# Which projection of the next group runs in the third and fourth chunk of a Mamba-2 scan

**Profile.** The page is one execution under the profiler, slowest core; times in us unless marked ns, Lnnn a source line. Parts: engine busy times, 40 slices in busy tenths (PEclk is TensorE's granted clock), DMA queues, the critical chain, the costliest instruction groups (busy, mean ns, idle before and its releaser), DMA issues.

```text
span 1536.3 us, 14503 instructions
## 1 busy us (share of the span) xinstructions
PE 1234.1 (80%) x4659; PEld 648.7 (42%) x4659; DVE 643.7 (42%) x1338; ACT 360.4 (23%) x901; POOL 190.5 (12%) x273
## 2 busy tenths in 40 slices
PE   4899989989989589863977955978969993696891
PEld 2455655656556434332323422433444442332340
DVE  1347567567567632043221214267534323221123
ACT  1234334334334300010211102112154421111110
POOL 1003223233132310000000010000000000100002
PEclk9899999999999589985998987988979996798896
DMA  9630971641630855144899746000090009499935
GB/s 342 216 109 19 337 250 52 212 167 59 212 123 21 342 203 195 67 171 175 344 422 422 316 156 232 1 1 0 1 274 1 1 21 364 167 391 421 422 161 193
DMA packets 100520, 291.14 MB, mean 190 GB/s; under 512 B 16800, under 2 KB 49872, under 8 KB 84192
## 3 DMA queue, kind: packets, MB, share of 16 engines
q1 hardware_dynamic: 76160, 241.32, 41.8%
q10 hardware_dynamic: 18240, 26.91, 5.1%
q0 software_dynamic: 6048, 22.02, 3.9%
HBM read 270.24 MB, written 27.85 MB: 194 GB/s over the span
## 4 chain that ended last, share of the span: by engine, by line
PE 46%; issue 24%; DMA 7%; DVE 7%; POOL 4%; ACT 3%; DVEq 3%; POOLq 2%; SPq 2%; ACTq 2%
PE bank L635 38%; DMA wts<-in_moe_w 4%; DVE wts L1481 1%; DMA work<-in_ada_w 1%; POOL work L560 1%; POOLq L559 1%; SPq L395 1%; ACTq L1305 1%; DVE work L1481 1%; PE bank L890 1%; PE bank L1074 1%; POOL work L625 1%; ACT xn L1432 1%; POOL work L614 1%; DVEq L1496 1%
## 5 line engine op out<-in xcount | busy, mean ns | idle before, releaser
L635 PE MATMUL bank<-wts 128*128 128x512 f32 (+1 forms) x1280 | 471.4, 525 | 4.7 <-DVE work L1481 4.7
L635 PE MATMUL bank<-wts,work 128*64 128x512 f32 (+1 forms) x1120 | 381.0, 618 | 35.0 <-DMA wts<-in_moe_w 15.1
L635 PEld LDWEIGHTS bank<-wts 128*128 128x128 f32 x1280 | 248.0, 197 | 204.8 <-issue 186.7
L635 PEld LDWEIGHTS bank<-wts,work 128*64 128x64 f32 (+1 forms) x1120 | 147.9, 168 | 249.2 <-issue 235.4
L1153 ACT ACTIVATE work<-bank 128x512 f32<-128x512 f32 (+1 forms) x120 | 62.8, 539 | 260.9 <-PE bank L635 206.8
L1481 DVE SCALAR_TENSOR_TENSOR work<-work,bank 128x256 f32<-128x256 f32 x58 | 24.3, 420 | 224.0 <-ACT work L1334 217.3
L635 PE MATMUL bank<-work 128*64 128x512 f32 (+2 forms) x304 | 101.5, 589 | 17.3 <-DVEq L1783 15.6
L1481 DVE SCALAR_TENSOR_TENSOR work<-work 128x512 f32<-128x512 f32 (+5 forms) x129 | 99.6, 772 | 22.1 <-ACT work L1212 8.9
L1481 DVE SCALAR_TENSOR_TENSOR wts<-wts,cond 128x1024 f32<-128x1024 f32 x68 | 88.1, 1296 | 4.2
L1334 ACT ACTIVATE work<-bank 128x256 f32<-128x256 f32 x26 | 10.0, 384 | 270.3 <-PE bank L635 270.3
L663 PE MATMUL bank<-ident,xn 128*128 128x128 f32 x128 | 27.0, 374 | 53.9 <-DVE xn L1512 37.6
(11 more groups left out here) (203 smaller groups left out, 1252.9 us busy)
## 6 DMA issues: line engine op xcount, KB each, us to landing
wts<-in_moe_w SPq DMA_DIRECT2D x90, 1024.0 KB, 21.7
wts<-in_ada_w SPq DMA_DIRECT2D x10, 4096.0 KB, 13.8
work<-in_moe_w SPq DMA_DIRECT2D x24, 1024.0 KB, 21.3
wts<-in_ssd_w_in SPq DMA_DIRECT2D x16, 1024.0 KB, 10.1
slot_rows<-work ACTq DMA_DIRECT2D x26, 512.0 KB, 7.8
xn<-in_moe_w SPq DMA_DIRECT2D x12, 1024.0 KB, 21.6
wts<-in_ssd_w_in SPq DMA_DIRECT2D x16, 512.0 KB, 13.6
work<-running_sums ACTq DMA_DIRECT2D x32, 256.0 KB, 3.3
```

The lines of the kernel that those rows point to most:

```text
L635: return pe.matmul(out, lhsT, rhs, start=(k == 0), stop=(k == n - 1))
```

**Starting point.**

- time, median of 3 runs: 1537.65 us (1535.99 to 1544.04)
- the profiled execution: time: 1538.15 us
- its span in the trace: 1536.3 us
- mean granted TensorE clock: 0.89 of full speed
- PE busy: 1234.1 us, 80% of the span
- DVE, ACT, POOL busy: 643.7, 360.4, 190.5 us
- scan, from its first transposes to the first product of the output projection: 97 to 547 us of the span

**Computes.**

```python
def ssd_mixer(h, w_in, conv_w, conv_b, dt_bias, a_log, d_skip, norm_w, w_out):
    proj = h @ w_in
    z = proj[..., :SSD_D_INNER]
    xbc = proj[..., SSD_D_INNER:SSD_D_INNER + SSD_CONV_DIM]
    dt = proj[..., SSD_D_INNER + SSD_CONV_DIM:]
    xbc = jax.nn.silu(causal_depthwise_conv(xbc, conv_w, conv_b))
    ...
    y = ssd_chunked_scan(xs * dt[..., None], dt * A, Bm, Cm)
    y = y + xs * d_skip.reshape(G, J, 1)
    y = y * jax.nn.silu(z).reshape(b, l, G, J, P)
    y = rms_norm(y.reshape(b, l, G, J * P)) * norm_w.reshape(G, J * P)
    return y.reshape(b, l, SSD_D_INNER) @ w_out
```

**Modification.** It moves work between chunks and adds none:

- PE: the fourth `project_x` (j = 3) runs at the end of the third chunk, in the place of the third `project_z`. In the fourth chunk two `project_z` run (j = 2 in the place of `project_x`, j = 3 at the end as before).
- `ada_total` runs in the fourth chunk of its own group, after the first of the two `project_z`, and no longer in the next group's first chunk.
- DVE: the `ada_sum` slices run in the first, second and third chunk (3 + 3 + 2). In the fourth chunk `conv` of the fourth x projection and `z_silu` of the third z projection stand ahead of the wait for `pe_y`; `conv_silu`, the fourth `z_silu` and `ada_picked` stand behind it.
- ACT follows: in the fourth chunk `z_tanh` of the third z projection comes right behind `conv_in`, and `conv_tanh` ahead of the square.

The diff:

```diff
@@ -804,16 +804,19 @@
 
                 for j in range(NT):
                     scan_in(g, par, j)
-                    if j == 0 and not first:
-                        pe.wait_ge(sem("d_ps"), g)
-                        ada_total(ada[0][:, 0], GC).then_inc(sem("pe_ad"), 1)
                     if not last:
                         if j == 0:
 
                             pe.wait_ge(sem(f"group_w{1 - par}"), even * 64 + (64 if par == 0 else 128))
-                        project_x(g + 1, 1 - par, j)
+                        if j < NT - 1:
+                            project_x(g + 1, 1 - par, j)
+                        else:
+                            project_z(g + 1, 1 - par, j - 1)
                     elif j == 0:
                         gate(0, (0, 1))
+                    if j == NT - 1:
+                        pe.wait_ge(sem("d_ps"), g + 1)
+                        ada_total(ada[0][:, 0], GC).then_inc(sem("pe_ad"), 1)
                     if j > 0:
                         turn_y(g, j - 1)
                     elif not first:
@@ -821,7 +824,10 @@
                         pe.wait_ge(sem("d_ad"), count("d_ad", g))
                     scan_out(g, par, j)
                     if not last:
-                        project_z(g + 1, 1 - par, j)
+                        if j == NT - 2:
+                            project_x(g + 1, 1 - par, j + 1)
+                        else:
+                            project_z(g + 1, 1 - par, j)
 
             pe.wait_ge(sem("d_ada"), 2)
             group(0, 0, True, False, 0)
@@ -829,8 +835,6 @@
                 group(i * 2 + 1, 1, False, False, i)
                 group(i * 2 + 2, 0, False, False, i + 1)
             group(G - 1, 1, False, True, G // 2 - 1)
-            pe.wait_ge(sem("d_ps"), G)
-            ada_total(ada[0][:, 0], GC).then_inc(sem("pe_ad"), 1)
             turn_y(G - 1, NT - 1)
 
 
@@ -1264,18 +1268,26 @@
                         load_sums(g if j < 2 else g + 1, (j + 2) % NT)
                     if not last:
                         conv_in(g + 1, 1 - par, j)
+                        if j == NT - 1:
+                            z_tanh(g + 1, j - 1)
                     if j > 0:
                         y_out(g, par, j - 1)
                     elif not first:
                         y_out(g - 1, 1 - par, NT - 1)
 
+                    if j == NT - 1 and not last:
+                        conv_tanh(g + 1, j)
                     act.wait_ge(sem("p_y"), count("p_y", m + 1))
                     if due(m):
                         act.wait_ge(sem("pe_yt"), count("pe_yt", m))
                     act.activation(yn, yb, ACT.Square, scale=0.5 * GC ** -0.5, accum_out=yss).then_inc(sem("a_sq"), 1)
                     if not last:
-                        z_tanh(g + 1, j)
-                        conv_tanh(g + 1, j)
+                        if j < NT - 2:
+                            z_tanh(g + 1, j)
+                        if j < NT - 1:
+                            conv_tanh(g + 1, j)
+                        else:
+                            z_tanh(g + 1, j)
                     act.wait_ge(sem("p_rs"), m + 1)
                     act.activation(yn, yb, ACT.Copy, scale=yrs).then_inc(sem("a_yn"), 1)
 
@@ -1643,8 +1655,10 @@
                     dve.drain()
                     dve.wait_ge(sem("a_ex"), count("a_ex", m + 1))
                     dve.tensor_tensor(wmat, decay, rep(cbm, JH), ALU.mult).then_inc(sem("d_w"), 1)
-                    if j == 0 and not first:
-                        ada_picked(g - 1)
+                    if j == NT - 1:
+                        if not last:
+                            conv(g + 1, 1 - par, j)
+                            z_silu(g + 1, 1 - par, j - 1)
 
                     dve.wait_ge(sem("pe_y"), m + 1)
                     if due(m):
@@ -1665,26 +1679,31 @@
                         dve.wait_ge(sem("pe_st"), count("pe_st", g * (NT - 1) + j + 1))
                         dve.tensor_tensor(state, state, bank[7][:, 0:GC], ALU.add).then_inc(sem("d_st"), 1)
                     if not last:
-                        conv(g + 1, 1 - par, j)
-                        z_silu(g + 1, 1 - par, j)
+                        if j < NT - 1:
+                            conv(g + 1, 1 - par, j)
+                        if j < NT - 2:
+                            z_silu(g + 1, 1 - par, j)
                         conv_silu(g + 1, 1 - par, j)
+                        if j == NT - 1:
+                            z_silu(g + 1, 1 - par, j)
                     elif j == 0:
                         gate(0, (0, 1), gatebc0)
 
-                    if j == 1:
+                    if j == 0:
                         dve.wait_ge(sem("ada_in"), g * 16 + 16)
                         ada_sum(ada[0], range(0, 3))
+                    if j == 1:
+                        ada_sum(ada[0], range(3, 6))
                     if j == 2:
-                        ada_sum(ada[0], range(3, 6))
-                    if j == 3:
                         ada_sum(ada[0], range(6, KD)).then_inc(sem("d_ps"), 1)
+                    if j == NT - 1:
+                        ada_picked(g)
 
             group(0, 0, True, False)
             with dve.Fori(0, G // 2 - 1) as i:
                 group(i * 2 + 1, 1, False, False)
                 group(i * 2 + 2, 0, False, False)
             group(G - 1, 1, False, True)
-            ada_picked(G - 1)
 
 
             dve.wait_ge(sem("p_y"), count("p_y", G * NT))
```

**After the run.** Change in run time: -2.5%.

The changed kernel takes 1499.7 us (median of 4 runs, 1497.44 to 1502.5), the kernel before takes 1540.03 us beside it (4 runs, 1535.99 to 1544.04). The ratio is 0.9746, with a 95% interval from 0.9723 to 0.977: 40 us faster. The forecast was 1494.5, with a range from 1488 to 1506.

The account below looks back on a forecast made before the run. The prediction took two PE waits per group border and the slow x projection behind them as the cost. It summed 6 x 6.5 + 4.5 = 43.5 us off 1538.15 to 1494.5 us, range 1488 to 1506.

Parts of the forecast that it names:

- What bounds the border: Border between groups: two PE waits (2.23 and 1.55 us), then an x projection 2.07 us too long at a low clock.
- The stretch: From the third chunk's scan_out to the end of the next group's first x projection: 30.81 us falls to 24.14.
- the wait of 0.4 us before the fourth z projection: In the fourth chunk PE waits some 0.4 us for the third z_silu, between 0 and about 1 us.
- the lower bound: Before the fourth z projection: the wait is 0 if DVE's conv is a little faster than 3.01 us.
- 6.5 us per border: Saving at each of six borders, 6.67 us less about 0.2, with ends of 5.5 and 7.1.
- where 0.2 was counted: Third chunk: wmat comes some tenths later because the second has three full slices; about 0.2 us lost, between 0 and 0.5.
- The last border and group: Border into the group without projections gains 4.5 us (2.0 to 6.8); slices inside that group zero, give or take 2.
- the 2.34 us worked out: Last group's start up to turn_y, at full clock without waits: 0.55 plus half of 3.58 us.
- The late load: Rival: the 4 MB load comes due too soon, 5 us margin; at a 40 us load, 1615 us; chance 0.03.
- The new wait: Rival: fourth z projection waits 1 us longer and the clock falls, 1.0 + 2.07 us per border, 1513 us; chance 0.13.
- Given back behind the scan: Rival: time-bound weight loads behind the scan make PE wait 43 us more, 1538 us, no change; chance 0.03.
- The range of the first case: Main forecast's own range for the whole kernel, 1489 to 1501 us; chance 0.80.

Follow-up runs that it names:

- The products in the waits: Kernel before, with unread products on PE in both border waits (5 ahead of a group's first scan_in, 4 ahead of ada_total): 1528.22 us, ratio 0.9908.
- the two second executions: The kernel before and the changed kernel, each run unedited and profiled once more: 1539.74 us and 1501.8 us.
- the later slices: Changed kernel, last group's sum slices 4 + 4 in its second and third chunk, its ada_total behind the fourth chunk's scan_out: 1498.11 us, ratio 0.9727.
- the weights first: Changed kernel, with SP issuing the next group's 3 MB of projection weights ahead of the 4 MB load for the sum: 1563.07 us, ratio 1.0147.
- the sum alone: Kernel before, sum slices moved to the first three chunks and ada_total to the fourth, projections left in place: 1517.12 us, ratio 0.9839.

**Why the prediction held, and where it was off.**

- **What bounds the border: right.** Two waits and the clock behind them. The products in the waits measure the clock's part at 2.4 us without touching the waits; the forecast took 2.07 for the projection and 0.5 for `ada_total`.
- **The stretch: right.** 24.14 forecast, 23.91 measured. The pieces come to 23.91 instead of 23.74; the wait of 0.4 us before the fourth z projection did not come. DVE's `conv` takes 2.40 us there and not 3.01, the case that I had as the lower bound; POOL is idle from 244.4 to 253.0 us.
- **6.5 us per border: right.** The stretch gained 6.90 and the six borders 6.56 each, so 0.34 went elsewhere, where 0.2 was counted.
- **The last border and group: the term that was mis-sized.** I counted 4.5 us for the border, between 2.0 and 6.8, and "zero, give or take 2" for the slices inside the last group. Together they gave 2.3. Up to the second chunk's first transposes the kernel before needs 10.88 us (the wait of 2.04, then 498.76 to 507.60) and the changed one 7.19 (461.25 to 468.44). That is 3.7 gained, less than the 4.5 but held down by what I had named: up to `turn_y` pass the 2.34 us worked out, then PE waits 1.92 us for the first `wmat`, and what follows runs slower, 2.54 us (465.90 to 468.44) instead of 1.33 (506.27 to 507.60). From the second chunk on the group takes 1.4 us longer, 40.40 instead of 38.99: the second chunk loses 3.7 and the third 0.5, the fourth gains 2.8, where I had set a loss and a gain of 1 us against each other. The slices of the first chunk stand ahead of the second chunk's `wmat`, no x projection covers them, and the load is late by 2.04 us. Between the two second executions the parts are 4.6 and -2.5, so the split varies and the sum, 2.1, hardly does. The 4.3 us that the later slices take off are more than this loss, because 4 + 4 is another placing than that of the kernel before.
- **The late load: the margin was rightly sized.** Forecast 5 us in the middle groups. The load issued at 250.25, with 13.4 us as the median landing, is there at some 263.6, and the first slice starts at 269.34: 5.7 us. In the last group the same load was late, for two reasons: DVE was ready 14.7 us after its issue, with no x projection ahead of the first slice, and it took 16.7 us, the longest of seven (12.8 to 14.3 the other six). The margin was worked out for the middle groups alone. The Trainium skill (DMA: Bandwidth & Descriptors, "Two DMAs through the same engine are not ordered") says that nothing orders transfers across the engines. No run here shows that this cost anything in the middle groups: with the 4 MB load first in the queue it landed in 12.8 to 16.7 us, with the weights first they landed in 5.8 to 12.5 and the load in 13.0 to 19.6.
- **The new wait: right to be a rival.** It did not come in the changed kernel, and it came with 1.54 us when the third chunk had one slice more and `ada_total` stood elsewhere. I had DVE 0.4 us late at that place and it was 0.4 us early: that no wait came was in part luck, and the forecast's 0.80 rested on tenths of a microsecond. The clock that the rival charged with the wait did not fall behind five of the six z waits there, of 1.54 to 1.66 us; a wait of 1 us was not tried.
- **Given back behind the scan: refuted.** That part took 991.96 us against 989.7, not 43 more.
- **The range of the first case: wrongly added up.** From its own ends, 6 x 5.5 + 2.0 is 35 us, so its upper end is 1503 and not 1501. The measured 1499.7 lies inside either.

The scan's forecast, 43.5, was 1.9 above the measured 41.6, and 4.1 above the 39.4 between the two second executions (447.30 and 407.91). The rest of the 5.2 us between 1494.5 and the median of 1499.7 lies outside the scan. Some of it is the measurement's own: beside the changed kernel, the kernel before took 1540.03, 1.9 more than the 1538.15 that the forecast's sum started from. Where the rest is from is not settled. The windows ahead of the scan, first of the kernel before, then of the changed kernel:

```profile
40.00:97.00 57.00, 49.55 (x162) 28.12 (x160) 22.38 (x52) 12.24 (x27) 1.29 (x8) 0.92 0.43 145
```

```profile
40.00:97.00 57.00, 51.12 (x153) 28.45 (x152) 19.06 (x47) 10.53 (x22) 1.29 (x8) 0.83 0.43 146
```

The same code runs there at a granted clock of 0.83 instead of 0.92, and the scan begins 3.9 us later. Over all profiles the clock there is 0.83, 0.85 and 0.84 (the changed kernel twice, the sum alone) or 0.90 to 0.92 (the kernel before twice and the other four). The changed kernel with the last group's slices later, whose code ahead of the scan is the same too, starts at 98.48, so the change as such does not force the later start. Both profiled executions of the changed kernel were also the slowest of their four (1502.5 and 1507.32), so their late starts need not hold for its median. Whether it is chance between executions or something in how each program is laid out was not tried.

**What to carry to other kernels.**

A wait on PE costs its own length and then what the clock may take from the products behind it: here 3.8 us of waiting took 2.4 to 2.8 us more, and both must stand in the sum. Before moving work, follow the engine that PE waits for through the whole new order and count its slices at the tightest wait; here three slices in place of two ahead of that wait, and two left behind it, made no gain out of 39 us. A stage that has no cover of its own, like a last pass without the next one's projections, is worked out apart, with its loads' due times, and may need an order of its own.

**What the runs showed of the hardware that was not expected.**

- The length of a wait alone did not tell whether the clock fell behind it: in one execution it fell behind two waits of 2.22 us and not behind four of 2.12 or 2.13, in another behind one of 1.89 us and not at once behind five of 1.54 to 1.66.
- A wait of 2.96 us was followed by `ada_total` at full rate (0.57 us to the next start) and only then by a projection of 8.67 us: the clock fell behind the wait with a delay, at five of six borders of that run.
- Products that nobody reads made the kernel faster, ratio 0.9908 (0.9874 to 0.9942).
- The granted clock over one and the same code ahead of the scan was 0.83 to 0.92 in different profiles, with the scan's start between 97.26 and 101.72.
